# Dilated attention in eleven bundles per head: where the pieces of a head stand between the projections

**Trace summary.** The page is one execution under the profiler, slowest core; times in us unless marked ns, Lnnn a source line. Parts: engine busy times, 40 slices in busy tenths (PEclk is TensorE's granted clock), DMA queues, the critical chain, the costliest instruction groups (busy, mean ns, idle before and its releaser), DMA issues. The chain is left out here.

```text
span 3747.7 us, 49383 instructions
## 1 busy us (share of the span) xinstructions
PE 3258.5 (87%) x19857; PEld 2900.2 (77%) x19880; DVE 1698.1 (45%) x3383; ACT 1213.5 (32%) x2368; POOL 340.9 (9%) x250
## 2 busy tenths in 40 slices
PE   6999997788877758979999779999996989989997
PEld 6888886788666658978788678888886877878786
DVE  5555554443666744445555333322334444333333
ACT  3333332362433325434544322121123323222222
POOL 0000000000344420000000020101110000011111
PEclk9999999898989979989999589999997888589999
DMA  4222221222455542221111012122121000013332
GB/s 138 68 60 60 68 68 34 80 67 75 131 149 160 145 118 82 77 64 34 39 36 54 3 29 65 55 72 62 57 76 28 17 18 9 1 43 99 92 95 74
DMA packets 400626, 253.18 MB, mean 68 GB/s; under 512 B 22288, under 2 KB 385936, under 8 KB 400400
## 3 DMA queue, kind: packets, MB, share of 16 engines
q1 hardware_dynamic: 399760, 246.36, 22.5%
q0 software_dynamic: 640, 3.67, 0.3%
HBM read 247.89 MB, written 2.10 MB: 67 GB/s over the span
## 5 line engine op out<-in xcount | busy, mean ns | idle before, releaser
L376 PE MATMUL proj<-slab_hi,hx_hi 128*128 128x384 f32 (+1 forms) x1664 | 590.7, 355 | 33.1 <-DVE o_lo L465 10.4
L341 DVE TENSOR_TENSOR slab_lo<-raw,slab_hi 128x1536 fp32r<-128x1536 f32 (+2 forms) x276 | 435.2, 1591 | 381.6 <-ACT slab_hi L334 381.0
L377 PE MATMUL proj<-slab_lo,hx_hi 128*128 128x384 f32 (+1 forms) x1664 | 561.0, 337 | 0.0
L378 PE MATMUL proj<-slab_hi,hx_lo 128*128 128x384 f32 (+1 forms) x1664 | 560.9, 337 | 0.0
L334 ACT ACTIVATE slab_hi<-raw 128x1536 fp32r<-128x1536 f32 (+2 forms) x276 | 348.6, 1289 | 404.3 <-PE scores L378 216.6
L376 PEld LDWEIGHTS proj<-slab_hi,hx_hi 128*128 128x128 f32 x1664 | 326.7, 196 | 37.2 <-DVE o_lo L465 10.9
L377 PEld LDWEIGHTS proj<-slab_lo,hx_hi 128*128 128x128 f32 x1664 | 326.5, 196 | 0.6
L378 PEld LDWEIGHTS proj<-slab_hi,hx_lo 128*128 128x128 f32 x1664 | 324.6, 195 | 0.0
L376 PE MATMUL proj<-hx_hi,slab_hi 128*128 128x512 f32 x480 | 200.6, 418 | 3.3 <-DVE hx_lo L436 1.8
L378 PE MATMUL proj<-hx_hi,slab_lo 128*128 128x512 f32 x480 | 192.0, 400 | 0.0
L377 PE MATMUL proj<-hx_lo,slab_hi 128*128 128x512 f32 x480 | 191.9, 400 | 0.0
(11 more groups left out here) (516 smaller groups left out, 7133.9 us busy)
## 6 DMA issues: line engine op xcount, KB each, us to landing
raw<-in_ada_w SPq DMA_DIRECT2D x96, 512.0 KB, 4.3
raw<-in_ffn_w SPq DMA_DIRECT2D x176, 256.0 KB, 3.4
raw<-in_w_in_a SPq DMA_DIRECT2D x146, 256.0 KB, 3.6
raw<-in_ffn_w SPq DMA_DIRECT2D x24, 768.0 KB, 5.8
raw<-in_w_in_b SPq DMA_DIRECT2D x50, 256.0 KB, 3.7
raw<-in_w_in_ab SPq DMA_DIRECT2D x48, 256.0 KB, 3.5
raw<-in_w_in_a SPq DMA_DIRECT2D x10, 768.0 KB, 5.0
raw<-in_w_in_b SPq DMA_DIRECT2D x10, 768.0 KB, 5.0
```

What stands on the lines that cost most here:

```text
L341: e.tensor_tensor(lo, src, hi.bitcast(F32), ALU.subtract).then_inc(*s_lo.up())
L376: e.matmul(dst, lh, rh, start=first, stop=False)
L377: e.matmul(dst, lh, rl, start=False, stop=False)
L378: return e.matmul(dst, ll, rh, start=False, stop=last)
```

**Timings so far.**

| What | Value |
| --- | --- |
| median of 3 runs | 3754.36 us (3754.28 to 3758.02) |
| the profiled execution: its time | 3749.46 us |
| its span | 3747.7 us |
| TensorE busy in the span | 3258.5 us (87%) |
| VectorE busy | 1698.1 us (45%) |
| ScalarE busy | 1213.5 us (32%) |
| mean granted TensorE clock | 0.917 |

**Reference program.**

```python
def dilated_mixer(cols, cos, sin, q_gain, k_gain):
    qkv = cols.reshape(B, S, 3, N_GROUPS, A_HEADS, HEAD_DIM)      # S 512, 3 groups, 8 heads, 128
    q = apply_partial_rotary(rms_norm(qkv[:, :, 0], q_gain[:, None, :]), cos5, sin5)
    k = apply_partial_rotary(rms_norm(qkv[:, :, 1], k_gain[:, None, :]), cos5, sin5)
    v = qkv[:, :, 2]
    for g, (window, dil) in enumerate(DIL_PAIRS):                 # (128,1) (512,4) (2048,16)
        o, lse = dilated_window_attention(q[:, :, g], k[:, :, g], v[:, :, g], dil, window // dil)
        outs.append(o); lses.append(lse)
    alpha = jax.nn.softmax(jnp.stack(lses, axis=0), axis=0)
    return jnp.sum(alpha[..., None] * jnp.stack(outs, axis=0), axis=0)
```

**Patch.** The twelve attention pieces of a head and the six turns stood after eighteen different half tiles; now they stand after eleven. Several pieces can follow one half tile. T writes its six transposes over the scores in the unit's own score bank, where before four of them went into `tr_ps`, the bank of the turns. S of a later unit therefore waits for both copies out of that bank. Nothing else in the pieces is changed, and the engines' programs keep their order within a slot.

```diff
     QK_TURN = {3: 0, 5: 1, 11: 0, 13: 1, 19: 0, 21: 1}
-    DIL_ATT = {7: "S0", 8: "S1", 9: "T0", 10: "S2", 12: "T1", 14: "W0", 15: "S3", 16: "T2", 17: "W1", 18: "T3", 20: "W2", 22: "W3"}
+    DIL_ATT = {7: ("S0",), 9: ("S1",), 11: ("T0",), 13: ("T1",), 15: ("W0", "S2"), 17: ("W1", "S3"), 19: ("T2",), 21: ("T3",), 23: ("W2", "W3")}
...
-                piece = DIL_ATT.get(hp) if h >= 0 else None
-                yield hp, hp // 2, hp % 2, piece[0] if piece else None, 4 * h + int(piece[1]) if piece else None
+                pieces = DIL_ATT.get(hp, ()) if h >= 0 else ()
+                yield hp, hp // 2, hp % 2, [(piece[0], 4 * h + int(piece[1])) for piece in pieces]
...
         def pe(e):
...
+                    for piece, u in pieces:
...
                         if u >= 2:
-                            e.wait_ge(*s_ex.at(u - 1))
+                                e.wait_ge(*s_pe1.at(u - 1))
                             e.wait_ge(*s_pe2.at(u - 1))
...
-                        e.wait_ge(*tr_busy)
                         for c in range(4):
-                            t = e.transpose(tr_ps[:, lo_of(c)], probs[u % 2][:, lo_of(c)], ident[:, :])
+                                t = e.transpose(score_ps[u % 2][:, lo_of(c)], probs[u % 2][:, lo_of(c)], ident[:, :])
                         t.then_inc(*s_pt1.up())
-                        tr_busy = s_pe1.at(u + 1)
-                        for c in range(2):
-                            t = e.transpose(score_ps[u % 2][:, 768 + c * P:896 + c * P], probs[u % 2][:, lo_of(4 + c)], ident[:, :])
+                            for c in range(4, 6):
+                                t = e.transpose(score_ps[u % 2][:, lo_of(c)], probs[u % 2][:, lo_of(c)], ident[:, :])
...
         def act(e):
...
-                        e.activation(probsT[u % 2][:, 512:768], score_ps[u % 2][:, 768:1024], ACT.Copy).then_inc(*s_pe2.up())
+                            e.activation(probsT[u % 2][:, 512:768], score_ps[u % 2][:, 512:768], ACT.Copy).then_inc(*s_pe2.up())
...
         def dve(e):
...
-                        e.tensor_copy(probsT[u % 2][:, 0:512], tr_ps[:, :]).then_inc(*s_pe1.up())
+                            e.tensor_copy(probsT[u % 2][:, 0:512], score_ps[u % 2][:, 0:512]).then_inc(*s_pe1.up())
```

More of the change, by code:

```diff
@@ L575, in pe @@
             for h in range(-1, AH):
-                for hp, j, half, piece, u in slots(h):
+                for hp, j, half, pieces in slots(h):
                     if h + 1 < AH:
@@ L612, in pe @@
-                    if piece == "T":
-                        e.wait_ge(*s_ex.at(u + 1))
-                        e.wait_ge(*tr_busy)
-                        for c in range(4):
-                            t = e.transpose(tr_ps[:, lo_of(c)], probs[u % 2][:, lo_of(c)], ident[:, :])
-                        t.then_inc(*s_pt1.up())
-                        tr_busy = s_pe1.at(u + 1)
-                        for c in range(2):
-                            t = e.transpose(score_ps[u % 2][:, 768 + c * P:896 + c * P], probs[u % 2][:, lo_of(4 + c)], ident[:, :])
-                        t.then_inc(*s_pt2.up())
@@ L622, in pe @@
[L622 to L632, removed]
+                    for piece, u in pieces:
+                        if piece == "S":
+                            b, r = h % 2, u % 4
+                            sc = score_ps[u % 2]
+                            if u >= 2:
+                                e.wait_ge(*s_pe1.at(u - 1))
+                                e.wait_ge(*s_pe2.at(u - 1))
+                            e.wait_ge(*s_qke.at(2 * NG * (h + 1)))
+                            e.wait_ge(*s_mask.at(RES))
+                            e.matmul(sc[:, 0:512], qT[b][:, 0, lo_of(r)], kT[b][:, 0, :], start=True, stop=False)
+                            t = e.matmul(sc[:, 0:512], identb[:, :], masks[:, r, 0:512], start=False, stop=True)
+                            for g in (1, 2):
+                                c = slice(384 + g * P, 512 + g * P)
+                                e.matmul(sc[:, c], qT[b][:, g, lo_of(r)], kT[b][:, g, lo_of(r)], start=True, stop=False)
+                                t = e.matmul(sc[:, c], identb[:, :], masks[:, r, c], start=False, stop=True)
+                            t.then_inc(*s_sc.up())
+                        if piece == "T":
+                            e.wait_ge(*s_ex.at(u + 1))
+                            for c in range(4):
+                                t = e.transpose(score_ps[u % 2][:, lo_of(c)], probs[u % 2][:, lo_of(c)], ident[:, :])
+                            t.then_inc(*s_pt1.up())
+                            for c in range(4, 6):
+                                t = e.transpose(score_ps[u % 2][:, lo_of(c)], probs[u % 2][:, lo_of(c)], ident[:, :])
+                            t.then_inc(*s_pt2.up())
+                        if piece == "W":
+                            b, r = h % 2, u % 4
+                            e.wait_ge(*s_pe1.at(u + 1))
+                            e.wait_ge(*s_pe2.at(u + 1))
+                            e.wait_ge(*s_evac.at(12 * (h + 1)))
+                            if u:
+                                e.wait_ge(*s_fin.at(u))
+                            values = [vv[b][:, 0, c, :] for c in range(NT)] + [vv[b][:, g, r, :] for g in (1, 2)]
+                            for c in range(6):
+                                t = e.matmul(out_ps[:, 0:HD], probsT[u % 2][:, lo_of(c)], values[c], start=(c == 0), stop=(c == 5))
+                            t.then_inc(*s_pv.up())
@@ L665, in act @@
                                          raw_[:, :, :, :].rearrange("p i a d -> p (i a) d"), ACT.Square).then_inc(*s_hsq.up())
[L666 to L675, removed]
-                        e.activation(probsT[u % 2][:, 512:768], score_ps[u % 2][:, 768:1024], ACT.Copy).then_inc(*s_pe2.up())
[L677 to L680, removed]
+                    for piece, u in pieces:
+                        if piece == "S":
+                            mx, nm, den, rden = (ustat(u)[:, n:n + 1] for n in range(4))
+                            e.wait_ge(*s_nm.at(u + 1))
+                            if u >= 2:
+                                e.wait_ge(*s_pt2.at(u - 1))
+                            e.activation(probs[u % 2][:, 0:768], score_ps[u % 2][:, 0:768], ACT.Exp, bias=nm, scale=SC, accum_out=den).then_inc(*s_ex.up())
+                        if piece == "T":
+                            e.wait_ge(*s_pt2.at(u + 1))
+                            if u >= 2:
+                                e.wait_ge(*s_pv.at(u - 1))
+                            e.activation(probsT[u % 2][:, 512:768], score_ps[u % 2][:, 512:768], ACT.Copy).then_inc(*s_pe2.up())
+                        if piece == "W":
+                            e.wait_ge(*s_pv.at(u + 1))
+                            e.wait_ge(*s_rd.at(u + 1))
+                            e.activation(y[:, u % 4, h * HD:(h + 1) * HD], out_ps[:, 0:HD], ACT.Copy, scale=ustat(u)[:, 3:4]).then_inc(*s_fin.up())
         def angles(e):
@@ L752, in dve @@
                         e.tensor_scalar((qT, kT)[a][b][:, gi % NG, :], tr_ps[:, :], gT[:, a, gi % NG:gi % NG + 1], None, ALU.mult).then_inc(*s_qke.up())
[L753 to L761, removed]
-                        e.tensor_copy(probsT[u % 2][:, 0:512], tr_ps[:, :]).then_inc(*s_pe1.up())
-                    if piece == "W":
-                        e.wait_ge(*s_ex.at(u + 1))
-                        e.reciprocal(ustat(u)[:, 3:4], ustat(u)[:, 2:3]).then_inc(*s_rd.up())
+                    for piece, u in pieces:
+                        if piece == "S":
+                            mx, nm = (ustat(u)[:, n:n + 1] for n in range(2))
+                            e.wait_ge(*s_sc.at(u + 1))
+                            step(e, e.reduce_max(mx, score_ps[u % 2][:, 0:768], AX.X))
+                            e.tensor_scalar(nm, mx, -SC, None, ALU.mult).then_inc(*s_nm.up())
+                        if piece == "T":
+                            e.wait_ge(*s_pt1.at(u + 1))
+                            if u >= 2:
+                                e.wait_ge(*s_pv.at(u - 1))
+                            e.tensor_copy(probsT[u % 2][:, 0:512], score_ps[u % 2][:, 0:512]).then_inc(*s_pe1.up())
+                        if piece == "W":
+                            e.wait_ge(*s_ex.at(u + 1))
+                            e.reciprocal(ustat(u)[:, 3:4], ustat(u)[:, 2:3]).then_inc(*s_rd.up())
         run(pe, act, dve, None, sp)
```

**After the run.** Slower: a run takes 0.82% more time than it did.

The kernel after took 3785.98 us (median of 4 runs, 3784.05 to 3789.24), the kernel before beside it 3754.32 us: a ratio of 1.0082, 95% interval 1.0066 to 1.0098, so 31.7 us slower.

What follows compares the result with a forecast made beforehand. The prediction took TensorE to bound the dilated stage and summed waits 66, clock 16 and later S2 2, less 36 for waits removed and 5 for switches, to +43 us: 3797 us, between 3774 and 3815.

Steps and rivals of the forecast that it cites:

- the strongest way to the other side: Dilated stage: reciprocals not really behind the rotations, so only savings remain, about 3714 us; chance of faster 0.05.
- T0's wait, the turns' wait and T1's wait go, about 36 us: TensorE, seven heads beside a projection: waits of 2.7, 1.7 and 0.7 us per head go, saving about 36 us.
- W3 waits 8.2 us, W1 2.4 us; 66 us beyond the wait that the last head had anyway: Output bank copy behind reciprocal and rotation: long wait counted six times, short one seven, 49 + 17 = 66 us.
- Seven fewer switches between projection and pieces give 5 us: TensorE, per head: seven fewer switches at an estimated 0.1 us each, saving another 5 us.
- The clock falls in six long waits, 16 us: TensorE after a 9.2 us wait: half clock for at least 5 us, losing 2.7 us, six times, about 16 us.
- The later S2 may cost 2 us in the last head: Last head of the dilated stage: S2 comes later, which may cost 2 us.

**Why the prediction was right.**

The forecast was 3797 us in a range of 3774 to 3815 us; the kernel took 3785.98 us, 31.7 us slower than before. The direction, the mechanism and its places were right, the size was 11 us too high.

The main cause: two W pieces (products with v) that share one output bank were set around a rotation. W3, the last unit's, cannot start until W2's product has been copied out, the copy needs W2's reciprocal, and VectorE makes that only after the rotation that belongs to the same slot. TensorE waited 70.5 us there in the eight heads, most of it in seven waits of some 7.9 us after half tile 23 and seven of some 2 us after half tile 17, where W1 waits in the same way for W0. With only the reciprocals moved ahead of the rotation, same bundles, same banks, the waits were 5.7 us and the kernel took 3704.5 us, 81 us less than the changed kernel and 47 us less than the original beside it. With only W2 moved one half tile forward it took 3722.73 us. The reciprocals in front are also the case that the prediction named as the strongest way to the other side, with 3714 us; it came out 6 to 10 us lower (by the ratio to the original beside it, or by the median).

Step by step:

- "T0's wait, the turns' wait and T1's wait go, about 36 us" (T turns a unit's probabilities, a turn those of q or k): right. In the trace before these were 19.2, 12.1 and 5.6 us; after, T1 alone keeps 3.2 us, all in the last head. The wait of 8.7 us in the last head, counted as absorbed by the new long wait, is gone as well. But the bank change is not worth the turns' 12.1 us by itself: with it alone, in the old slots, the kernel took 3756.29 us (ratio 1.0013, no gain), because S then waits 8.9 us for the score bank and the clock falls behind a wait that had mostly left it alone.
- "W3 waits 8.2 us, W1 2.4 us; 66 us beyond the wait that the last head had anyway": right in kind, a little large. The waits were 7.95 and 2.04 us; seven of each make 74.2 us by the forecast, and the trace has 70.5 us. The rows that the forecast went by give less already: the rotation ends 8.6 us after the half tile, not 8.8 (257.81 + 0.34 to 266.47 + 0.28), and a W takes 1.50 us, not 1.3; with the same 0.8 us for reciprocal and copy W3 waits 7.9 us.
- "Seven fewer switches between projection and pieces give 5 us": too small; the 0.1 us for each was an estimate that named no row. With the reciprocals in front, a head takes 68.95 us against 74.87 us in the original (from one W0 copy to the next). The three waits removed explain 2.74 + 1.73 + 0.75 us of these 5.92 us, less the 0.74 us that W3 still waits: 4.48 us. The remaining 1.44 us per head, some 10 us over seven heads, are left for the switches and the short stops at them. This is worked out, not measured by itself.
- "The clock falls in six long waits, 16 us": right in kind and nearly in size. Filling the long waits with 44 matmuls whose output is not used kept the clock at 1.00 and moved the end of the stage forward by 22 us. Some 3 us of that lie in the last head behind W3, where the original worked at half clock as well after its 8.7 us wait (its row 625 to 627 us has 0.50), and 0.8 us were lost in one head of the original (75.69 us against 74.87). That leaves about 18 us for the change, of which some 2.6 us lie behind short waits, which the forecast had not counted: in two of seven heads the clock fell there too.
- "The later S2 may cost 2 us in the last head": no sign of it. From the copy of the seventh head's W3 to the last copy of the stage it took 36.7 us before (613.28 to 649.98), of which 2.1 us are half tile 23 that still followed, and 25.9 us after (656.59 to 682.45): the difference, 8.7 us, is the rotation's wait that the long wait absorbed.

What the sum mis-sized is therefore several small terms: the new waits are some 4 us less, the switches and short stops give some 5 us more, the last head lost nothing where 2 us were counted, and the clock took some 2 us more. Together these are 9 of the 11 us; the rest was not split further. The terms are estimates from single profiled executions, so the close sum is no proof of each.

The Trainium skill, page "TensorE: Matmul & The Clock Gate", section "What's actually happening", says that the array has two clock states, half and full, that the throttled one is the default, and that activity releases the throttle. The traces agree: where a stretch lies inside one state the granted clock reads 0.50 or 1.00. By that rule the long waits cost more than their length, and they did, by about 2.4 us each (W3 and the eight matmuls behind it in the timeline of one head).

**What to carry to other kernels.**

When pieces are regrouped, look at every small operation that another engine's buffer hangs on and ask what it now stands behind in its own engine's program: a reciprocal of 0.16 us behind a rotation of some 7 us held TensorE longer than all the waits that the regrouping removed. Put such operations ahead of the long chain of their slot, then regroup; here that order turns a loss of 31.7 us into a gain of about 47 us. And count what a wait costs TensorE after it as well as in it: the clock's fall added about 2.4 us to each wait of 7.9 us.

**What the runs showed of the hardware.**

A wait of about 2 us does not cost the same each time. In the changed kernel the short wait of W1 for the output bank (2.04 us, at half tile 17) was followed by half clock in two of seven heads; these stretches show one of each kind, the first with its W1 from 300.28 us, the second some 246 us later.

```profile
300.00:302.00 2.00, 1.72 (x8) 1.75 (x9) 0.68 (x2) 1.39 (x5) 0.00 (x0) 0.55 0.04 8
...
546.00:548.00 2.00, 1.42 (x13) 1.45 (x14) 0.99 (x2) 1.31 (x4) 0.00 (x0) 1.00 0.00 0
```

With only W2 moved, the same wait was followed by half clock in five of seven heads, and each such head was 1.7 us longer (71.95 against 70.25 us); with the long waits filled, in none. In the kernel with only the bank changed, T0's wait for its exponential was 2.7 us long, as in the original, and half clock followed it in all seven heads, in the original in two. The Trainium skill's page "TensorE: Matmul & The Clock Gate", section "What's actually happening", says that the window in which activity is watched runs freely and does not start anew with the kernel, so that the point of the switch depends on where in it the first matmul falls; the two kinds of the same wait fit that, though no run here shows the window itself. For a forecast it means that a short wait has two prices, and that a change elsewhere in the stage can switch between them.
